# High and low part of an expert's output stacked on the two halves of the partitions

### What is the reference?

```python
def hier_moe(h, wg, bg, we, be, w_gate, w_up, w_down):
    ...
    eidx = g[:, None] * EXPERTS_PER_GROUP + idx
    comb = jnp.sum(jax.nn.one_hot(eidx, N_EXPERTS, dtype=jnp.float32) * w_k[..., None], axis=1)
    hg = jnp.einsum('td,edf->tef', t, w_gate)
    hu = jnp.einsum('td,edf->tef', t, w_up)
    hid = jax.nn.silu(hg) * hu * comb[..., None].astype(t.dtype)
    out = jnp.einsum('tef,efd->td', hid, w_down)
    return out.reshape(bsz, n, d)
```

### Which lines change?

For an expert of at most 64 tokens, other than the last two, `yh` and `yl` no longer lie in two tiles. One tile now holds both: for the first 512 columns the high part is on partitions 0 to 63 and the low part on 64 to 127, and for the last 512 columns the other way round. ScalarE writes the high part with two copies of 64 partitions, VectorE the low part with two subtractions of 64 partitions, each to the other half of the partitions. `selT` has the same 64 rows on both halves already, so that one product of 128 rows sums high and low part, and a combine is two products in place of four.

```diff
@@ -686,9 +686,11 @@
                 dst = y_parts(e)[0]
                 both = PS[:, 3:5, :].rearrange("p a n -> p (a n)")
                 if e < LAST - 1:
-                    fork(act, counts[e],
-                         lambda: act.copy(dst[:, 0:512], PS[:, 3, :]).then_inc(s["yh_done"], 1),
-                         lambda: act.copy(dst[:, :], both).then_inc(s["yh_done"], 1))
+                    def high_halves():
+                        act.copy(dst[0:HALF, 0:512], PS[0:HALF, 3, :])
+                        act.copy(dst[HALF:P, 512:], PS[HALF:P, 3, :]).then_inc(s["yh_done"], 1)
+
+                    fork(act, counts[e], high_halves, lambda: act.copy(dst[:, :], both).then_inc(s["yh_done"], 1))
                     return
 
                 act.wait_ge(s["wsum_b"], e - LAST + 2)
@@ -1213,9 +1215,15 @@
                                                           scalar=w, in1=high[:, :].bitcast(F32), op0=ALU.mult,
                                                           op1=ALU.subtract).then_inc(s["yl_done"], 1))
                     return
-                fork(dve, counts[e],
-                     lambda: dve.tensor_tensor(low[:, 0:512], PS[:, 3, :], high[:, 0:512].bitcast(F32), ALU.subtract)
-                     .then_inc(s["yl_done"], 1),
+
+                def low_halves():
+
+                    dve.tensor_tensor(high[HALF:P, 0:512], PS[0:HALF, 3, :], high[0:HALF, 0:512].bitcast(F32),
+                                      ALU.subtract)
+                    dve.tensor_tensor(high[0:HALF, 512:], PS[HALF:P, 3, :], high[HALF:P, 512:].bitcast(F32),
+                                      ALU.subtract).then_inc(s["yl_done"], 1)
+
+                fork(dve, counts[e], low_halves,
                      lambda: dve.tensor_tensor(low[:, :], PS[:, 3:5, :].rearrange("p a n -> p (a n)"),
                                                high[:, :].bitcast(F32), ALU.subtract).then_inc(s["yl_done"], 1))
 
@@ -1736,6 +1744,12 @@
                 b = c_banks(e, i)
                 parts = y_parts(e)
 
+                def stacked():
+                    for h in range(2):
+                        mm = pe.matmul(PS[:, b + h, :], m[:, i * P:(i + 1) * P], parts[0][:, 512 * h:512 * (h + 1)],
+                                       start=True, stop=True)
+                    mm.then_inc(done, 1)
+
                 def few():
                     for q, part in enumerate(parts):
                         for h in range(2):
@@ -1751,7 +1765,7 @@
                                            start=(first and q == 0), stop=(stop and q == 1))
                     mm.then_inc(done, 1)
 
-                fork(pe, counts[e], few, many)
+                fork(pe, counts[e], stacked if e < LAST - 1 else few, many)
 
             def add_sum(i):
 
```

### What did one profiled run look like?

One profiled execution on the slowest core, in us unless ns is written; L12 is line 12 of the kernel. 1 busy time (PEld: TensorE's weight loads), 2 busy tenths in 40 slices (PEclk: granted clock), 3 DMA queues, 4 the chain that ended last, 5 costly groups with the idle time before them and its releaser, 6 DMA issues.

```text
span 491.7 us, 6547 instructions
## 1 busy us (share of the span) xinstructions
PE 443.7 (90%) x2424; PEld 239.7 (49%) x2424; DVE 250.9 (51%) x465; ACT 116.8 (24%) x220; POOL 39.8 (8%) x41
## 2 busy tenths in 40 slices
PE   0889999999999997699999999999999999899750
PEld 0445555555544444595554454554555545455220
DVE  4452725647763668991123343344444444335487
ACT  3300185383411015151111111111111111021200
POOL 2000042063000000380000000000000000000000
PEclk9989999999999999699999999999999999999885
DMA  8999993309999569307999999999999999999112
GB/s 314 387 387 355 304 389 128 129 1 249 394 388 401 233 197 356 134 2 237 345 396 395 349 370 397 393 390 394 396 396 389 393 396 396 391 391 403 66 45 85
DMA packets 65363, 149.48 MB, mean 304 GB/s; under 512 B 3624, under 2 KB 4504, under 8 KB 64936
## 3 DMA queue, kind: packets, MB, share of 16 engines
q1 hardware_dynamic: 63776, 143.33, 79.3%
q10 hardware_dynamic: 1384, 5.46, 2.8%
q0 software_dynamic: 160, 0.10, 0.4%
HBM read 147.28 MB, written 1.60 MB: 303 GB/s over the span
## 4 chain that ended last, share of the span: by engine, by line
PE 75%; DVE 9%; DMA 8%; issue 3%; ACT 3%; SPq 1%; DVEq 0%; ACTq 0%
PE PS L1668 18%; PE PS L1462 12%; PE PS L1552 8%; PE PS L1706 8%; PE PS L1674 6%; PE PS L1742 4%; DMA ring<-in_ex_w_gate 4%; DMA ring<-in_w_ada 4%; PE PS L1400 3%; PE PS L1629 3%; PE PS L1445 2%; PE PS L1411 2%; PE PS L1713 1%; PE PS L1750 1%; PE PS L1688 1%
## 5 line engine op out<-in xcount | busy, mean ns | idle before, releaser
L1668 PE MATMUL PS<-ring,xs 128*64 128x256 f32 x896 | 102.9, 382 | 1.1 <-DMA ring<-in_ex_w_gate 1.1
L1668 PEld LDWEIGHTS PS<-ring,xs 128*64 128x64 f32 x896 | 61.9, 137 | 37.4 <-issue 8.9
L1462 PE MATMUL PS<-hT,ring 128*128 128x388 f32 x192 | 67.0, 502 | 2.4 <-DVE hT L856 2.4
L1706 PE MATMUL PS<-ring,hTs 128*64 128x512 f32 x224 | 52.6, 612 | 2.6 <-DVE yl L1209 2.2
L1462 PEld LDWEIGHTS PS<-hT,ring 128*128 128x128 f32 x192 | 36.8, 194 | 30.6 <-issue 3.9
L1231 DVE SCALAR_TENSOR_TENSOR y<-PS,comb,y 128x1024 f32<-128x1024 f32 x39 | 49.8, 1278 | 0.3 <-PE PS L1750 0.3
L1706 PEld LDWEIGHTS PS<-ring,hTs 128*64 128x64 f32 x224 | 15.2, 140 | 32.4 <-issue 32.3
L1217 DVE TENSOR_TENSOR yl<-PS,yh 128x512 fp32r<-128x512 f32 x12 | 8.3, 692 | 40.8 <-ACT yh L690 40.8
L1674 PE MATMUL PS<-ring,xs 128*128 128x512 f32 x64 | 28.0, 592 | 0.0
L690 ACT CAST yh<-PS 128x512 fp32r<-128x512 f32 x12 | 7.0, 586 | 80.4 <-PE PS L1706 55.5
L1162 DVE SCALAR_TENSOR_TENSOR hid<-sg,PS 128x256 f32<-128x256 f32 x14 | 5.9, 421 | 39.3 <-PE PS L1668 39.3
(11 more groups left out here) (264 smaller groups left out, 566.6 us busy)
## 6 DMA issues: line engine op xcount, KB each, us to landing
ring<-in_ex_w_gate SPq DMA_DIRECT2D x16, 2048.0 KB, 12.9
ring<-in_ex_w_up SPq DMA_DIRECT2D x16, 2048.0 KB, 13.3
ring<-in_ex_w_down SPq DMA_DIRECT2D x16, 2048.0 KB, 13.7
ring<-in_w_ada SPq DMA_DIRECT2D x12, 2048.0 KB, 15.0
ring<-in_w_in SPq DMA_DIRECT2D x3, 2048.0 KB, 20.6
ring<-in_w_out SPq DMA_DIRECT2D x2, 2048.0 KB, 17.2
rows<-row_scratch ACTq DMA_DIRECT2D x3, 1024.0 KB, 8.2
xn<-in_x_sample SPq DMA_DIRECT2D x2, 512.0 KB, 6.7
```

Of the source, the lines that this page charges most:

```text
L1462: mm = pe.matmul(PS[:, w % 4, 0:W], wt[:, k, (w % 4) * P:(w % 4 + 1) * P], hT[:, k, :], start=(k == 0), stop=(k == KD - 1))
L1668: mm = pe.matmul(PS[HALF * h:HALF * (h + 1), j, 0:FE // 2], x[:, k, 0:HALF], w[:, k, h * (FE // 2):(h + 1) * (FE // 2)], start=(k == 0), s ...
L1706: mm = pe.matmul(PS[HALF * h:HALF * (h + 1), 3, :], x, w[:, f, h * 512:(h + 1) * 512], start=(f == 0), stop=(f == KF - 1))
```

### What were the times without the change?

| what | value |
|---|---|
| time, median of 3 runs | 494.59 us (493.97 to 494.76) |
| the profiled execution's own time | 493.6 us |
| its span | 491.7 us |
| PE (TensorE) busy | 443.7 us, 90% |
| DVE (VectorE) busy | 250.9 us, 51% |
| ACT (ScalarE) busy | 116.8 us, 24% |
| combine products on 64 rows (L1742), yh part | 84 of 491 ns |
| HBM read | 147.28 MB |

### What was predicted before the run?

TensorE, almost without a gap and with weight loads close behind, was taken as the bound. Waits of +6.7 us less 3.6 us of products, partly absorbed by the weight wait, left about 2.5 us: 497.1 us, range 494.8 to 499.3 us.

### What happened to the run time?

Change in run time: +1.6%.

| | before | after |
|---|---|---|
| median | 494.67 us (4 runs, 493.97 to 495.27) | 502.79 us (4 runs, 502.07 to 504.2) |
| ratio after to before, 95% interval | | 1.0155 (1.0121 to 1.019) |
| span of the profiled execution | 491.7 us | 500.4 us |
| PE busy | 443.7 us | 441.3 us |
| DVE busy | 250.9 us | 261.2 us |

What follows compares the result with a forecast made beforehand.

Steps and rivals of the forecast that it cites:

- Direction and path: Expert phase: second copy and subtraction delay the accumulation that each first combine awaits; slower by over 0.2% given chance 0.77.
- the spare 0.3 us: Before an expert's first combine: slack left between the accumulation's end and the combine's start, after signalling, behind the 3.60 us gate product.
- The length of the chain: Ahead of the accumulation: second copy about 0.5 us, second subtraction about 0.6 us, 1.1 us together; wait 0.5 to 0.8 us.
- The assumed overlap: Second ScalarE copy and second VectorE subtraction: about 0.5 and 0.6 us more "with some overlap", 1.1 us together.
- The number of waits: First combines: eleven experts wait, one more being hidden behind a wide expert's gate product; about 6.7 us in all.
- What the products bring: Combines of twelve stacked experts, three each: two 128-row products take 0.57 us, not 0.67; 0.10 us less each, 3.6 us.
- The loads: Weight loads close behind TensorE: up to 1.1 us of delay absorbed; without new waits only about 0.5 us gained, 494.1 us.
- The sum: TensorE in total: +6.7 - 3.6 = +3.1 us, up to 1.1 us absorbed by the weight wait, about 2.5 us reaching the end.
- the assumed 0.3 us: Between the accumulation's end on VectorE and the first combine's start on TensorE: about 0.3 us of signalling.

### Why was the prediction right in its mechanism and wrong in its size?

**The cause of the measured outcome.** Splitting one copy and one subtraction of 128 partitions into two of 64 each doubled the time of both, and they stood in front of the accumulation that the next first combine waits for. TensorE waited 12.0 us at ten first combines. With that one accumulation moved ahead of the subtractions the changed kernel took 494.54 us beside 495.11 us for the kernel before; with copy and subtraction split and the old products kept it took 504.6 us; with the 128-row products alone 493.93 us.

**Direction and path: right.** The forecast was slower, by way of the longer chain of copy, subtraction and accumulation, which was said to outgrow the spare 0.3 us behind the gate product. That is the wait the trace shows.

**The length of the chain: mis-sized, the step that failed.** The forecast put the second copy at about 0.5 and the second subtraction at about 0.6 us "with some overlap", 1.1 us together, and then a wait of 0.5 to 0.8 us. Measured: the second copy started 0.59 us after the first, the second subtraction 0.70 us after the first, and the accumulation 0.72 us after the second subtraction, where before it had started 0.61 us after the only one (359.68 - 359.07). That is 0.59 + 0.70 + 0.11 = 1.40 us. The combine then began 382.14 - 381.68 = 0.46 us after the accumulation's end, where about 0.3 us was assumed. 1.40 + 0.16 - 0.26 (spare: 361.52 - 360.96 - 0.30, before, where the accumulation ended at 359.68 + 1.28 = 360.96 us) = 1.30 us, and the combine was 1.30 us late. Ten times 1.2 us is 12.0 us of waiting; the forecast had 6.7.

Three things were too small in it. The forecast's own terms, 1.1 us more and 0.3 us to spare, gave a wait of 0.8 us, but its sum took 0.61 us each (6.7 / 11) without a reason: 0.2 us of the miss. The assumed overlap is another 0.3 us (1.40 in place of 1.1). The later start behind the accumulation is 0.16 us.

The overlap did not come. Before, the accumulation started 0.08 us ahead of the subtraction's end; between halves of the partitions no pair overlapped, neither in the changed kernel nor where the halves stayed in place. The Trainium skill has this rule in "VectorE: DVE Perf Modes", section "Two Vector instructions with no wait between them": an instruction whose input or output starts in another group of 32 partitions than the last one's in that memory starts only when all earlier ones have finished. The trace agrees: 0.70 us between starts of subtractions that last 0.68 or 0.69 us.

On ScalarE, two copies on the same partitions (309.89 and 310.21 us, before) started 0.32 us apart and lasted 0.41 us, 0.09 us of overlap; the two half copies started 0.59 us apart and lasted 0.58 us, none. The Trainium skill says of ScalarE that "Back-to-back ACTIVATEs overlap by ≈ 93 ns" ("ScalarE: Activation LUTs", section "What ACT_TABLE_LOAD costs"); the first pair agrees, the half copies differ, and here they decide. The first pair reads another memory than the half copies do, but two copies out of PSUM on the same partitions (114.14 us, before, 0.46 to 0.48 us each) took 0.84 us together, so they overlapped by about 0.1 us too. That ScalarE's missing overlap comes from the change of partitions is thus likely, but no run isolates it.

**The number of waits: nearly right.** Eleven were forecast, ten came. The first combine of the last stacked expert had 1.1 us more work of TensorE between its down product and the next gate product (row broadcasts for the end), and waited 0.3 us only.

**What the products bring: too high.** The forecast took 0.10 us for each of 36 combines, 3.6 us. With the products alone the time from one 64-slot expert to the next, its period, fell by 0.15 us (13.15 to 13.00), half of the 0.30 us that three combines should have given: only the combine ahead of the transposes passed its 0.10 us on; ahead of an expert product the next stage started 0.65 or 0.66 us after the combine, where it had been 0.66 or 0.67 us. What sets this floor was not tested.

**The loads: right, but for 0.4 us.** The forecast let up to 1.1 us of the delay go into the wait for weights, and held that without new waits the loads would take most of the gain. The 1.1 us for a gate matrix did go, and 0.4 us for a down matrix, which the forecast didn't count, went with it. With the products alone the waits for weights rose from 1.5 to 3.6 us, so that the time stayed nearly where it was.

**The sum.** Among the experts, the profiled execution of the changed kernel lost 8.42 us. +12.0 us of waits, +0.3 us at the last stacked expert and -1.5 us of weight waits leave 12.0 + 0.3 - 1.5 - 8.42 = 2.4 us for all that the products gave. That is more than twelve times 0.15 us, as they gave more where other products stand between: with the row broadcasts near the end three combines gained 0.59 us (443.20 - 428.87 = 14.33 us before, 452.88 - 439.14 = 13.74 us in after). The forecast had +6.7 - 3.6 - up to 1.1, about +2.5 us, hence 497.1 us in place of 502.79. A difference of two nearly equal terms carries the error of both, and the range of 494.8 to 499.3 us was too narrow for a first term known only as 0.5 to 0.8 us times eleven.

### What carries over to other kernels?

The time of the copy and of the subtraction was set by the elements for each partition, 512 in both: 64 partitions cost what 128 cost (0.58 and 0.59 us, 0.68 and 0.69 us), so a split by partitions doubled it, and instructions on different halves did not overlap here. Before work is moved from a busy TensorE to idle engines, look at what stands behind the new instructions in their queue: here it was an unrelated accumulation with 0.3 us to spare, and putting it first made the same change free. Halving the array work of a short stage between long ones is worth only what the next stage's start gives back.

### What did the runs show of the hardware?

Two things were not expected.

TensorE's granted clock dropped in different places in the profiled executions, in code that is the same there. The windows 139.5 to 146 us, in the mixing half (length; busy time and count of PE, PEld, DVE, ACT and POOL; granted clock, DMA share, GB/s), of before:

```profile
139.50:146.00 6.50, 6.50 (x21) 3.17 (x21) 5.97 (x13) 0.94 (x2) 0.00 (x0) 1.00 1.05 388
```

and of after:

```profile
139.50:146.00 6.50, 6.50 (x16) 2.85 (x16) 6.11 (x13) 0.94 (x2) 0.00 (x0) 0.74 1.05 388
```

A clock of 0.74 is a mixture of the two levels: from 140.5 to 143 us it was 0.50 in after, the level of 1.2 GHz, and up to 140 us and from 144.6 us on it was 1.00, the level of 2.4 GHz. In both kernels TensorE had done the same ahead of it: short products on both sides of a wait of 0.49 us for ScalarE, which ended at 138.7 us before and at 138.6 us in after. The first eight products of this stage took 3.54 us before and 5.24 us in after, which had been 0.14 us ahead: this is the 1.56 us by which its experts began later. The kernel with the accumulation moved, the one with the split alone and the one with the products alone show 0.74 there as well, the kernel before with the move shows 1.00. So in these six profiles, one for each kernel, the drop goes with whether copies, subtractions or combine products were changed; whether that is chance is not shown. The times do not show a lasting cost of it: two of the four kernels with the drop took 494.54 and 493.93 us. And the same kernel varies by itself: in the 25 executions of the kernel before the mean granted clock ran from 0.971 (492.35 us) down to 0.957 (498.13 us). Near the end it was the other way round: over the last down product before had 0.71 and after 1.00:

```profile
459.50:464.50 5.00, 5.00 (x18) 1.44 (x18) 2.98 (x6) 0.00 (x0) 0.00 (x0) 0.71 0.00 0
```

```profile
469.40:473.30 3.90, 3.90 (x18) 2.06 (x20) 3.02 (x6) 0.00 (x0) 0.00 (x0) 1.00 0.02 4
```

From 459 to 461 us the clock was 0.50 in before, again the level of 1.2 GHz. In both TensorE had waited 2.2 us just ahead of it for the low part of the expert before. The two shifts of 1.56 and -1.18 us (3.88 - 5.06) nearly cancel, so the spans of the two profiles can be compared; one stretch alone could have been charged to the change. What decides the place wasn't found.

The second: a 64-slot first combine that had to wait started 0.41 to 0.54 us after the accumulation's end, in the changed kernel and with the split alone, but the first combine of a 128-slot expert 0.27 us after it (306.02 to 306.29 us, before). A third combine of a 64-slot expert that waited near the end started 0.31 us after it in the changed kernel (466.19 us), with the very products whose first combines took longer. In the sum above, 0.16 us of this is counted against the assumed 0.3 us; it is measured, its cause open.
